# Order of diagonal weights, GLU matmuls and LayerNorm in the mixer of a streaming-encoder block

## The diff under test

The diagonals of batches 0 and 1 of a chunk's convolution are recorded ahead of the next chunk's GLU, those of batches 2 and 3 after the matmuls of batches 0 and 1. The LayerNorm is applied four chunks at a time, ahead of each group of side 0's gates, and its second step works in place.

```diff
+        def conv_tail(c, zi, zk):
+            pe_batch(c, 0, zi, zk)
+            pe_batch(c, 1, zi, zk)
+            gen_batch(c, 2)
+            gen_batch(c, 3)
+            pe_batch(c, 2, zi, zk)
+            pe_batch(c, 3, zi, zk)
+            cv, ck = cstate.pop(("bank", c))
+            P.op("dve", lambda e, o=R1[:, c, :], a=cv, s=vecs[:, V_DWB, c:c + 1]: e.tensor_scalar(o, a, s, None, ALU.add),
+                 reads=[ck, ("vecs",)], writes=[("R1", c)])
...
         for c in range(NDC):
+            if prev is not None:
+                gen_batch(prev[0], 0)
+                gen_batch(prev[0], 1)
             cur = glu_chunk(c)
             if prev is not None:
-                conv_chunk(*prev)
+                conv_tail(*prev)
                 if prev[0] >= 1:
                     stats_chunk(prev[0] - 1)
             prev = (c,) + cur
-        conv_chunk(*prev)
+        gen_batch(prev[0], 0)
+        gen_batch(prev[0], 1)
+        conv_tail(*prev)
...
-        for c in range(NDC):
+        def ln_apply(c):
             t1, k1 = tmp_alloc(main)
             P.op("dve", lambda e, o=t1, a=R1[:, c, :]: e.tensor_tensor(o, a, mu[:, :], ALU.subtract),
                  reads=[("R1", c), ("mu",)], writes=[k1])
-            t2, k2 = tmp_alloc(main)
-            P.op("dve", lambda e, o=t2, a=t1: e.tensor_tensor(o, a, rstd[:, :], ALU.mult),
-                 reads=[k1, ("rstd",)], writes=[k2])
-            P.op("act", lambda e, o=R2[:, c, :], a=t2, s=vecs[:, V_CG, c:c + 1], bb=vecs[:, V_CB, c:c + 1]:
+            P.op("dve", lambda e, o=t1: e.tensor_tensor(o, o, rstd[:, :], ALU.mult),
+                 reads=[k1, ("rstd",)], writes=[k1])
+            P.op("act", lambda e, o=R2[:, c, :], a=t1, s=vecs[:, V_CG, c:c + 1], bb=vecs[:, V_CB, c:c + 1]:
                  e.activation(o, a, AF.Silu, bias=bb, scale=s),
-                 reads=[k2, ("vecs",)], writes=[("R2", c)])
+                 reads=[k1, ("vecs",)], writes=[("R2", c)])
...
                 sg = []
+                if side == 0:
+                    for c in range(dq * 4, dq * 4 + 4):
+                        ln_apply(c)
                 for cl in range(4):
                     gv, gk = pbank(main)
```

More of the change, by code:

```diff
@@ L394, in glu_chunk @@
             return zi, zk
[L396 to L422, removed]
@@ new lines, in mix, with gen_batch @@
+        NB = (CW + 7) // 8
+        cstate = {}
+        def gen_batch(c, bi):
+            ks = list(range(bi * 8, min(bi * 8 + 8, CW)))
+            js = []
+            for k in ks:
+                j = rot("dg", NDG)
+                js.append(j)
+                wsc = dww[:, c, k:k + 1]
+                if k % 2 == 0:
+                    P.op("dve", lambda e, o=dg[:, j, :], s=wsc: e.tensor_scalar(o, ident[:, :], s, None, ALU.mult),
+                         reads=[("ident",), ("dww",)], writes=[("dg", j)])
+                else:
+                    P.op("act", lambda e, o=dg[:, j, :], s=wsc: e.activation(o, ident[:, :], AF.Identity, scale=s),
+                         reads=[("ident",), ("dww",)], writes=[("dg", j)])
+            cstate[(c, bi)] = (ks, js)
@@ new lines, in pe_batch, with fn @@
+        def pe_batch(c, bi, zi, zk):
+            if bi == 0:
+                cstate[("bank", c)] = pbank(main)
+            cv, ck = cstate[("bank", c)]
+            ks, js = cstate.pop((c, bi))
+            def fn(e, ks=ks, js=js, cv=cv, zi=zi):
+                ins = None
+                for k, j in zip(ks, js):
+                    ins = e.matmul(cv, dg[:, j, :], zt[:, zi, 2 + k:2 + k + TN], start=(k == 0),
+                                   stop=(k == CW - 1), skip_group_check=True)
+                return ins
+            P.op("pe", fn, reads=[("dg", j) for j in js] + [zk], writes=[ck])
@@ L438, in stats_chunk @@
                  reads=[("sq", i2), ("onesD",)], writes=[qb])
+        assert NB == 4
         prev = None
         for c in range(NDC):
+            if prev is not None:
+                gen_batch(prev[0], 0)
+                gen_batch(prev[0], 1)
             cur = glu_chunk(c)
             if prev is not None:
-                conv_chunk(*prev)
+                conv_tail(*prev)
                 if prev[0] >= 1:
```

## The program it belongs to

```python
z = n @ w_in[i]                       # n = rmsnorm(h), D = 2048, 12288 columns
...
y_a = spatial_gating(u_a, v_a, ...) @ w_a_proj[i]
y_b = conformer_conv(glu_a, glu_b, ...) @ w_b_proj[i]
m = jax.nn.sigmoid(gate_a) * y_a + jax.nn.sigmoid(gate_b) * y_b
h = h + m @ w_out[i]

def conformer_conv(a, b, dw_w, dw_b, ln_g, ln_b):
    z = a * jax.nn.sigmoid(b)
    y = lax.conv_general_dilated(      # causal, depthwise, width 31
        z, dw_w[:, None, :].astype(z.dtype), window_strides=(1,),
        padding=[(CONV_W - 1, 0)], dimension_numbers=('NWC', 'WIO', 'NWC'),
        feature_group_count=D_B) + dw_b
    return jax.nn.silu(layernorm(y, ln_g, ln_b))
```

## Baseline

| what | value |
|---|---|
| timed, median of 2 runs | 4028.49 us (3979.63 and 4077.35) |
| profiled execution, its own time | 3833.18 us |
| its span on the slowest core | 3830.5 us |
| TensorE busy | 3370.5 us, 88% of the span |
| VectorE, ScalarE busy | 716.3 us, 575.1 us |
| convolution matmuls (L415) | 237.3 us in 966 recorded |
| diagonal weights, VectorE (L406), ScalarE (L409) | 262 ns and 388 ns each |
| mean granted TensorE clock | 0.95 |

### Its profile

How to read it: one execution, slowest core, us unless ns; L and a number is a source line. 1 busy time by engine, 2 the same in 40 slices (tenths; PEclk the granted TensorE clock), 3 DMA queues, 4 the chain that set the end, 5 groups by cost and what they waited for, 6 DMA issues and landing times.

```text
span 3830.5 us, 43527 instructions; the slowest of 8 cores (3800.0 to 3830.5 us)
## 1 busy us (share of the span) xinstructions
PE 3370.5 (88%) x17306; PEld 1539.6 (40%) x17640; DVE 716.3 (19%) x1498; ACT 575.1 (15%) x1251; POOL 252.9 (7%) x232
## 2 busy tenths in 40 slices
PE   3999998877879979999758999969887997999977
PEld 1555443333334434444323444424333443444433
DVE  2111002222241220100232100022224022010023
ACT  1000002123330010000121000020334001000012
POOL 0000000000000000000000000000000000000000
PEclk9999998999999989999878999989999998999988
DMA  6999987842269979999696999986344998999984
GB/s 124 133 137 138 134 121 103 122 62 45 45 95 152 150 109 151 152 153 145 96 197 90 152 154 147 151 116 92 56 77 67 142 153 122 133 153 154 150 120 96
DMA packets 452166, 468.19 MB, mean 122 GB/s; under 512 B 6528, under 2 KB 443520, under 8 KB 451968
## 3 DMA queue, kind: packets, MB, share of 16 engines
q0 software_dynamic: 440496, 447.49, 80.7%
q1 hardware_dynamic: 11472, 17.90, 1.4%
HBM read 904.47 MB, written 8.39 MB: 238 GB/s over the span
## 4 chain that ended last, share of the span: by engine, by line
PE 83%; DVE 6%; DMA 6%; ACT 3%; issue 2%; SPq 1%; ACTq 0%; DVEq 0%; POOLq 0%
PE ps L184 76%; PE ps L415 5%; DMA ring<-win 3%; DVE arena L247 2%; DMA h<-xT 1%; PE ps L236 1%; ACT sq L234 1%; DMA ring<-wpg 1%; DVE rstd L241 1%; DMA oT<-tmp 1%; DVE tmp L463 1%; SPq L585 0%; DVE zt L389 0%; ACT dg L409 0%; DVE tmp L460 0%
## 5 line engine op out<-in xcount | busy, mean ns | idle before, releaser
L184 PE MATMUL ps<-arena,ring 128*128 128x512 bf16 (+1 forms) x13469 | 2869.7, 371 | 171.2 <-DVE arena L247 89.8
L184 PEld LDWEIGHTS ps<-arena,ring 128*128 128x128 bf16 x13760 | 1291.5, 98 | 1694.9 <-issue 203.3
L273 DVE TENSOR_TENSOR arena<-tmp,ps 128x512 bf16<-128x512 f32 x176 | 121.0, 688 | 1135.6 <-PE ps L184 1135.6
L415 PE MATMUL ps<-zt,dg 128*128 128x512 bf16 x966 | 237.3, 403 | 89.5 <-DVE dg L406 49.9
L263 ACT ACTIVATE tmp<-ps 128x512 f32<-128x512 f32 x176 | 105.1, 597 | 1068.5 <-PE ps L184 1068.4
L234 ACT ACTIVATE sq<-h 128x512 bf16<-128x512 f32 x160 | 94.1, 624 | 882.3 <-PE ps L236 456.6
L415 PEld LDWEIGHTS ps<-zt,dg 128*128 128x128 bf16 x992 | 98.7, 102 | 222.4 <-issue 129.6
L236 PE MATMUL ps<-sq,onesD 128*128 128x512 bf16 (+1 forms) x189 | 81.4, 448 | 115.0 <-ACT sq L234 108.8
L409 ACT ACTIVATE dg<-ident,dww_sb 128x128 bf16<-128x128 bf16 x480 | 150.4, 388 | 75.2 <-PE ps L415 71.9
L302 DVE SCALAR_TENSOR_TENSOR h<-ps,h 128x512 f32<-128x512 f32 x64 | 44.1, 690 | 560.6 <-PE ps L184 560.6
L184 PE MATMUL ps<-ring,arena 128*128 128x512 bf16 x502 | 114.8, 390 | 26.1 <-DVE arena L247 25.6
(11 more groups left out here) (81 smaller groups left out, 792.6 us busy)
## 6 DMA issues: line engine op xcount, KB each, us to landing
ring<-win POOLq DMA_DIRECT2D x48, 2048.0 KB, 19.0
ring<-f1g POOLq DMA_DIRECT2D x22, 2048.0 KB, 17.8
ring<-f1u POOLq DMA_DIRECT2D x22, 2048.0 KB, 17.8
ring<-f2g POOLq DMA_DIRECT2D x22, 2048.0 KB, 16.1
ring<-f2u POOLq DMA_DIRECT2D x22, 2048.0 KB, 16.2
ring<-f1d POOLq DMA_DIRECT2D x16, 2048.0 KB, 17.9
ring<-f2d POOLq DMA_DIRECT2D x16, 2048.0 KB, 16.5
ring<-wa POOLq DMA_DIRECT2D x8, 2048.0 KB, 16.0
```

Of the source, the lines that this page charges most:

```text
L184: ins = e.matmul(out_ap, l, r, start=stt, stop=(last and i == n - 1), skip_group_check=True)
L273: P.op("dve", lambda e, o=tl.g(f), a=tv, b=bv: e.tensor_tensor(o, a, b, ALU.mult), reads=[tk, bk], writes=[tl.gk(f)])
L415: ins = e.matmul(cv, dg[:, j, :], zt[:, zi, 2 + k:2 + k + TN], start=(k == 0), stop=(k == CW - 1), skip_group_check=True)
```

## Expected

TensorE was taken to bound the mixer. Diagonal waits of 87.8 us less 15 and 5 left about 68; with 26 for LayerNorm and 10 for slow restarts, about 104 us off 4028 gave 3920 us, range 3715 to 3975.

## Measured

Faster: a run takes 3.2% less time than it did.

The time fell to 0.9679 of before (95% interval 0.9649 to 0.9709), taken over the executions in which neither die was held back, because in the others of either kernel the cores of one die or both were granted a lower clock and the launch took up to 4348 us, so that the medians over all (3870.25 us of 10 before, 3951.53 us of 11 after) do not show the change, nor does the 4028.49 us of the first two runs. The profiled executions took 3833.18 us before and 3710.75 us after; three timed ones after took 3710.10, 3711.59 and 3720.97 us.

A forecast was written before the change was run, and what follows sets the result against it.

The forecast's parts named there:

- The waits for diagonals: Convolution: TensorE's 87.8 us of waits for fresh diagonal weights should go, except in each half's last, back-to-back convolution.
- Batches 2 and 3: Convolution: 5 us given back on these diagonals, whose buffers are freed only by batches 0 and 1.
- the strong case for a slower kernel: Batches 2 and 3, behind the GLU's evictions, stall TensorE 4 us in each of 32 chunks: 128 us, 4052 us; slower 0.03.
- The part given back: GLU, new weight quarters: TensorE arrives sooner and waits about 3 us longer at each of five waits, 15 us.
- The LayerNorm: Ahead of the first gate: sigmoid about 17 us sooner, so waits of 12.8 and 12.85 us go, 26 us.
- the clock term: Just after the sigmoid wait: matmuls at 0.45 instead of 0.22 us should speed up, some 10 us over both stages.
- The second step that failed: Whole kernel: the sum of about 104 us was taken off the timed median of 4028 us, giving 3920 us likeliest.
- The range's lower end: Whole kernel: 3715 us, described as the profiled time of 3833 us less the gain.

## Review

### Why the prediction was right in its mechanisms and wrong in its size

**Main cause.** The kernel is faster because TensorE no longer stands still for work that other engines could have done earlier: 85.0 us of waits for diagonal weights and 25.7 us of waits for a sigmoid behind sixteen Silu calls went, 14.5 us came back as longer waits for weight tiles, and TensorE's busy time fell by 26.3 us for the same matmuls. That makes 122.5 us, and the span fell by 122.6 us (3830.5 to 3707.9). With the diagonals recorded earlier and the LayerNorm left as it was the kernel took 0.9733 of the time before (0.9687 to 0.9778), with the LayerNorm's new order alone 0.9922 (0.9884 to 0.9960), with both 0.9679 (0.9649 to 0.9709).

**The waits for diagonals: right.** The forecast was that 87.8 us would go except in the last convolution of each half. What is left is 2.7 us, in just those two. (Of the 33 waits, which the forecast put at 2.5 to 3.3 us each, 30 were that long; two in the last convolutions were 1.33 us and one 0.22 us.) Batches 2 and 3, whose buffers come free only after batches 0 and 1, were given 5 us and cause no wait that the trace shows; the strong case for a slower kernel, a 4 us stall in each chunk, did not come about.

**The part given back: right on the mean, lucky to the microsecond.** An earlier TensorE was expected to wait about 15 us longer for its GLU weights. On the slowest core it waits 37.4 instead of 22.9 us, 14.5 us more; over the eight cores it is 1.9 to 31.7 us more, 17.8 us on the mean. With the diagonals alone recorded earlier it was 21.6 us more on the slowest core, and with only the LayerNorm's second step put in place, which does not touch this stage, still 12.5 us more. So single executions and cores differ by as much as this term.

**The LayerNorm: right.** Both waits of 12.8 us went, as forecast. That the order does it and not the saved temporary was shown with the second step in place and the order left: two waits of 11.8 us stayed.

**The step that failed: the clock term.** The forecast put "some 10 us over both stages" on matmuls that run slowly after a gap, judging from the eight matmuls at 0.45 us behind the long wait. It came to 26.3 us, 19.6 of them in the convolution. The sum had looked at the one long wait, where little is to be had: the two gating stages were busy 5.3 us less. The gaps of 2.5 to 3.3 us that recur in each chunk, behind which no slow matmuls were worked out, cost more than their own length: after them 12 of the 32 convolutions took 8.3 us and more instead of about 6.9 us, and in one such, busy without a pause, the granted clock was 0.79 instead of 1.00. With the order left as it was and idle matmuls put into the gaps, the convolution's matmuls came down from 403 to 378 ns on the mean and the kernel took 0.9923 of the time (0.9895 to 0.9950), 330 matmuls more notwithstanding. So the gaps and not late batches made the matmuls slow. The forecast had the waits at 94 us in all, and 96.2 us were measured; the missing 16 us are this term. Six of the eight cores have all 17640 matmuls in the trace (the slowest has 17306), and there the busy time fell by 31.2 us on the mean; with the diagonals alone recorded earlier it fell by 25.0 us, so most of the term belongs to the short gaps.

The granted clock shows it where the pipeline runs between two weight waits. Of the kernel before, two such stretches of half 0 (PEclk is the third number from the end, as a share of 2.4 GHz):

```profile
838.00:912.00 74.00, 60.99 (x371) 28.71 (x377) 18.33 (x76) 26.64 (x80) 2.29 (x2) 0.94 0.21 30
...
922.00:992.00 70.00, 56.99 (x344) 26.61 (x350) 16.83 (x71) 24.62 (x75) 2.28 (x2) 0.90 0.16 25
```

and of the kernel after the same two, with the weight waits ahead of each:

```profile
815.00:832.00 17.00, 4.46 (x16) 1.54 (x14) 0.00 (x0) 0.00 (x0) 0.00 (x0) 0.65 1.14 165
832.00:888.00 56.00, 55.45 (x363) 26.81 (x369) 16.85 (x70) 26.79 (x80) 2.29 (x2) 0.98 0.16 23
888.00:902.00 14.00, 3.95 (x17) 1.58 (x17) 1.15 (x8) 0.36 (x2) 0.00 (x0) 0.76 1.19 180
902.00:960.00 58.00, 57.63 (x368) 27.47 (x374) 17.18 (x72) 27.05 (x80) 2.28 (x2) 0.97 0.22 34
```

The clock rose from 0.94 and 0.90 to 0.98 and 0.97 where TensorE works. Over the whole stage of half 0 it is 0.94 in both kernels, because the weight waits, around which it falls to 0.65 and 0.76, now take a larger share of the stage. They are not free for the matmuls either: over the stages of both halves 1494 recorded matmuls of the line that holds the GLU's took 246.7 us instead of 243.1 us. The Trainium skill, "TensorE: Matmul & The Clock Gate", section "A second HAM failure mode: psum-queue depth-cycling", tells of a kernel in which short idle times between groups of matmuls made the clock go back and forth while the median matmul was that of a kernel without this and the throughput fell. This case agrees: the convolution's median was 379 ns before and after, while its mean went from 403 to 379 ns.

**The second step that failed: what the sum was taken from.** The rows came from an execution of 3833 us, and the sum was taken off a timed median of 4028 us, which gave 3920 us. The execution to compare with 3833.18 us took 3710.75 us: 122 us less (3.2%), where 104 were forecast (2.7% of 3833), and far below the 3920 us. The range's lower end of 3715 us was said to be the profiled time less the gain, which would be 3729 us; it lay 118 us under that execution, and the result lies 4 us below it. Nothing but this low end brought the range near the result.

### What to carry to other kernels

A short gap that recurs between groups of matmuls can be worth more than its length: add what it does to the granted clock of the matmuls behind it, from the busy time of one group with and without a gap. What the feeding engines need to make is best recorded ahead of a long matmul group, as far as there are buffers for it: here two of four batches ahead left 2.7 us of waits out of 87.7. A gain ahead of a weight wait is to be counted off again; one gap for each wait gave 15 us here, against 17.8 us measured on the mean of the cores. Take a sum of rows off the time of the execution that the rows come from.

### What the runs showed of the hardware

A kernel with 330 more matmuls in its TensorE gaps, and nothing taken out, ran in 0.9923 of the time (0.9895 to 0.9950).

Behind gaps of 2.5 to 3.3 us some groups of matmuls ran at the full clock (1.00) and others below it (0.79 over 8.28 us); why one and not the other, no run here shows.

The mean granted clock of a stage can stay the same (0.94) while its matmuls become faster, since it also counts the idle time: it is to be read in the stretches in which the engine works.
